# Reordered final norms, context transposes and the last tile's projection, with eight weight remainders on GpSimd

## The diff under test

Five things change. The two norms between the stacks take the tiles in the order of `FINAL_NORMS`: F of tiles 0 and 1, then C0 of both, and so on, where each tile had F and then C0. The context transposes for the second layer (`hcT` 1) move behind `oN` and `doT` of the last tile of the first layer, and the bound for weight splits moves with them. At `hT` B one weight split may be taken ahead and not three. For the last tile of the second layer VectorE writes the hi part itself as it reads the transposes, then the full value and the remainder, and TensorE takes the six products of the hi part before the three with the remainder, for each half of the columns. The eight `yv` remainders are taken by GpSimd.

```diff
+FINAL_NORMS = (("F", 0), ("F", 1), ("C0", 0), ("C0", 1), ("F", 2), ("C0", 2), ("F", 3), ("C0", 3))
...
-    wide = [i for i, (key, _) in enumerate(s) if key in (("wout", "A"), ("wout", "B"), ("hcT", 1))]
+    wide = [i for i, (key, _) in enumerate(s) if key in (("wout", "A"), ("wout", "B"), ("doT", 0, TT - 1))]
...
-                end = n + 3
-            while split < min(n + units - (key[0] in ("Bproj", "BS") or key == ("Aqk", 2, 1) or key[0] == "hcT") + (key[0] == "nq") - (key[:2] == ("gate", "C1")), end):
+                end = n + 1
+            while split < min(n + units - (key[0] in ("Bproj", "BS") or key == ("Aqk", 2, 1) or key in (("hcT", 0), ("doT", 0, TT - 1))) + (key[0] == "nq") - (key[:2] == ("gate", "C1")), end):
...
-    if l == 0:
-        add("vvvv", "hcT", 1)
     before, last = tiles[-2:]
     for half in range(2):
         add("", "yo", l, last, half, 0)
     add("", "oN", l, last)
     add("v", "doT", l, last)
-    if l:
-        add("", "yb", last, 1)
-        add("", "yc", last, 1)
+    if l == 0:
+        add("vvvv", "hcT", 1)
     add("", "yx", l, before)
     add("v", "yo", l, last, 0, 1)
...
+                elif kind == "yv":
+                    half, q = key[1:]
+                    pool.wait_ge(yo_w_hi, yo_ws.index((half, q)) + 1)
+                    cut = slice(2 * q, 2 * q + 2)
+                    nc.gpsimd.tensor_tensor(yo_lo[half][:, cut], slot(chunk_at["yo", 1, half])[:, cut],
+                                            yo_hi[half][:, cut].bitcast(F32), ALU.subtract).then_inc(yo_w_lo, 1)
...
-                        for t in out_tiles(key):
-                            norm_roots("F", t)
-                            if t != TT - 2:
-                                norm_roots("C0", t)
+                        for ph, t in FINAL_NORMS[:5]:
+                            norm_roots(ph, t)
...
+            def final_squares(key, turns):
+
+                for ph, t in turns:
+                    if ph == "F":
+                        evacuated(act, key, out_jobs(key).index((t, 1)))
+                    else:
                         act.wait_ge(x_final, t + 1)
-                        square("C0", t)
+                    square(ph, t)
...
-            def final_norm(t):
+            def final_rows(t):
 
                 dve.wait_ge(rstd_ready, norm_no["F", t])
                 nc.vector.scalar_tensor_tensor(x[:, t], x[:, t], norms["F"][4][:, t:t + 1], fw,
                                                ALU.mult, ALU.mult).then_inc(x_final, 1)
-                norm_scale("C0", t)
...
-                elif kind == "yv":
-                    half, q = key[1:]
-                    dve.wait_ge(yo_w_hi, yo_ws.index((half, q)) + 1)
-                    cut = slice(2 * q, 2 * q + 2)
-                    nc.vector.scalar_tensor_tensor(yo_lo[half][:, cut], slot(chunk_at["yo", 1, half])[:, cut], 1.0,
-                                                   yo_hi[half][:, cut].bitcast(F32), ALU.mult, ALU.subtract).then_inc(yo_w_lo, 1)
...
                     for i, (t, n) in enumerate(out_jobs(key)):
                         cut = x[:, t, n * BANK:(n + 1) * BANK]
                         free(nc.vector.tensor_tensor(cut, full(dve, key, i)[:, :], cut, ALU.add))
-                        if n == 0:
-                            continue
                         if ph == "B":
-                            if t != TT - 2:
-                                final_norm(t)
-                        elif t:
+                            if (t, n) == (1, 1):
+                                final_rows(0)
+                                final_rows(1)
+                                norm_scale("C0", 0)
+                            elif (t, n) == (2, 0):
+                                norm_scale("C0", 1)
+                        elif n and t:
                             norm_scale("B", t - 1)
                     if ph == "A":
                         norm_scale("B", TT - 1)
+                    elif kind == "woutl":
+                        final_rows(TT - 1)
+                        norm_scale("C0", TT - 1)
...
-                    free(mul(v, full(dve, key, 0)[:, 0:3 * P].rearrange("p (f q) -> p f q", f=3), v))
+                    turned = full(dve, key, 0)[:, 0:3 * P].rearrange("p (f q) -> p f q", f=3)
+                    if (l, t) == (1, TT - 1):
+                        hi, lo = row_hi[t % 2][:, 3:6], branch_r[:, 3:6, t * P:(t + 1) * P]
+                        read_by_pe(dve, ("yo", 1, t - 2, 1, 1))
+                        mul(hi, turned, v).then_inc(last_hi, 1)
+                        free(mul(v, turned, v))
...
+                        nc.vector.scalar_tensor_tensor(lo, v, 1.0, hi.bitcast(F32), ALU.mult, ALU.subtract).then_inc(last_lo, 1)
+                    else:
+                        free(mul(v, turned, v))
                 elif kind == "cvT":
                     l = key[1]
                     conv_taps(l, CF * TAPS)
@@ -3054,12 +3065,22 @@
                         claim(pe, ("yo", l, t, half, 1), 0)
                         pe.wait_ge(ln_done, CF * (2 + l))
                         evacuated(pe, ("nPV", l, *neighbour_units()[-1]) if t < TT else ("cPV", l, NH - 1))
-                    else:
+                    elif (l, t) != (1, TT - 1):
                         evacuated(pe, ("doT", l, t))
                     src, tt = (branch if t < TT else cbranch), t % TT
-                    if l:
+                    turned_last = (l, t, piece) == (1, TT - 1, 1)
+                    if turned_last:
+                        pe.wait_ge(last_hi, 1)
+                    elif l:
                         pe.wait_ge(yo_x_lo, yo_xs.index((t, piece)) + 1)
-                    for k in yo_rows(t, piece) if l else ():
+                    for k in yo_rows(t, piece) if turned_last else ():
+                        for m in (yo_hi[half][:, k], yo_lo[half][:, k]):
+                            nc.tensor.matmul(b, row_hi[t % 2][:, k], m, start=False, stop=False)
+                    if turned_last:
+                        pe.wait_ge(last_lo, 1)
+                    for k in yo_rows(t, piece) if turned_last else ():
+                        ins_ = nc.tensor.matmul(b, branch_r[:, k, t * P:(t + 1) * P], yo_hi[half][:, k], start=False, stop=k == 5)
+                    for k in yo_rows(t, piece) if l and not turned_last else ():
```

More of the change, by code:

```diff
@@ L331, in schedule @@
             split += 3
-        if split_jobs(key) or key[0] == "dFp" or key in (("hT", "B"), ("hcT", 0), ("hcT", 1)) or (key[0] == "BS" and key[1] + 1 < BH):
+        if split_jobs(key) or key[0] == "dFp" or key in (("hT", "B"), ("hcT", 0), ("doT", 0, TT - 1)) or (key[0] == "BS" and key[1] + 1 < BH):
             end = min(b for b in (*bounds, heads) if b > n)
@@ L795, in hybrid_stack_kernel @@
         yo_w_hi, yo_w_lo, yo_x_hi, yo_x_lo = (sem(n) for n in ("yo_w_hi", "yo_w_lo", "yo_x_hi", "yo_x_lo"))
+        last_hi, last_lo = sem("last_hi"), sem("last_lo")
         mod_in, gate_row, gate_saved, silu_zero, sums_ready = (sem(n) for n in (
@@ L1106, in hybrid_stack_kernel @@
                 for t in range(norms[ph][2]):
-                    for name in ("F", "C0") if ph == "F" else (ph,):
+                    for name, i in FINAL_NORMS[2 * t:2 * t + 2] if ph == "F" else ((ph, t),):
                         n_tiles += 1
-                        norm_no[name, t] = n_tiles
+                        norm_no[name, i] = n_tiles
         norm_pe, n_tiles = {}, 0
@@ L1478, in _ @@
                             norm_roots("c0", t)
-                        for t in out_tiles(key):
-                            norm_roots("F", t)
-                            if t != TT - 2:
-                                norm_roots("C0", t)
+                        for ph, t in FINAL_NORMS[:5]:
+                            norm_roots(ph, t)
                 elif kind == "xf":
-                    norm_roots("C0", TT - 2)
+                    norm_roots(*FINAL_NORMS[5])
                 elif kind == "woutl":
-                    for t in out_tiles(key):
-                        norm_roots("F", t)
-                        norm_roots("C0", t)
+                    for ph, t in FINAL_NORMS[6:]:
+                        norm_roots(ph, t)
                     pool.wait_ge(x_final, TT)
@@ L1756, in _ @@
                             square("c0", t)
-                        squares_b(key)
+                        final_squares(key, FINAL_NORMS[:5])
                 elif kind == "woutl":
-                    squares_b(key)
+                    final_squares(key, FINAL_NORMS[6:])
                 elif kind == "xf":
-                    act.wait_ge(x_final, TT - 1)
-                    square("C0", TT - 2)
+                    final_squares(key, FINAL_NORMS[5:6])
                 elif kind == "Bproj":
@@ L2222, in _ @@
                 elif kind == "xf":
-                    final_norm(TT - 2)
+                    final_rows(TT - 2)
+                    norm_scale("C0", TT - 2)
```

(7 more changed lines are left out.)

## What the kernel has to compute

```python
def first_block(x, mem, ...):
    for i in range(DEPTH):
        h = rmsnorm(x, norm_w[i])
        ...
        x = x + branch @ w_out[i]
    return rmsnorm(x, final_norm_w)

def _layer(x, xc, ...):                       # twice; the context xc is updated in the first layer only
    h = _rms(x, g_pre) * (1.0 + scale) + shift
    hc = _rms(xc, g_pre) * (1.0 + mod_c[1]) + mod_c[0]
    ...
    a_out = _neighbourhood_attention(...)
    b_out = _diff_merge(_diff_attend(...), subln_g, lam_init)
    c_out = _conformer_conv(cv_a, cv_b, conv_w, conv_b, ln_g, ln_b)
    y = jnp.concatenate([a_out * jax.nn.silu(na_g), b_out * jax.nn.silu(df_g),
                         c_out * jax.nn.silu(cv_g)], axis=-1) @ w_out
    x_new = x + gate * _rms(y, g_post)
    ...
```

## The kernel as it stood

| | |
|---|---|
| time, median of 3 | 1670.2 us (1669.86 to 1672.01) |
| profiled execution's own time | 1673.24 us |
| its span | 1671.5 us |
| mean granted TensorE clock | 0.992 |
| TensorE (PE) busy | 1604.7 us, 96% |
| TensorE weight load (PEld) busy | 1281.7 us, 77% |
| VectorE (DVE) busy | 981.2 us, 59% |
| ScalarE (ACT) busy | 666.7 us, 40% |
| GpSimd (POOL) busy | 137.0 us, 8% |

### One profiled run, no edit

The page is one execution under the profiler, slowest core; times in us unless marked ns, Lnnn a source line. Parts: engine busy times, 40 slices in busy tenths (PEclk is TensorE's granted clock), DMA queues, the critical chain, the costliest instruction groups (busy, mean ns, idle before and its releaser), DMA issues.

```text
span 1671.5 us, 23003 instructions
## 1 busy us (share of the span) xinstructions
PE 1604.7 (96%) x8918; PEld 1281.7 (77%) x8918; DVE 981.2 (59%) x1787; ACT 666.7 (40%) x1324; POOL 137.0 (8%) x192
## 2 busy tenths in 40 slices
PE   6999999999999999998999999989998999999897
PEld 6977777887888888887888778865555887788676
DVE  1346454457466556565447786566665477776774
ACT  3366353414333324363322435244544325433652
POOL 3042010000000000001001000000111011000010
PEclk9999999999999999999999999999999999999999
DMA  8212233435655765452233111221002143213100
GB/s 288 77 44 83 102 141 92 114 82 137 170 156 132 161 171 153 142 127 76 82 111 98 51 51 39 101 100 40 0 26 93 48 160 85 58 39 126 51 14 38
DMA packets 171235, 161.35 MB, mean 97 GB/s; under 512 B 40358, under 2 KB 154264, under 8 KB 171096
## 3 DMA queue, kind: packets, MB, share of 16 engines
q1 hardware_dynamic: 151928, 126.97, 25.8%
q10 hardware_dynamic: 16928, 25.27, 4.6%
q0 software_dynamic: 2272, 7.64, 1.4%
HBM read 149.80 MB, written 11.18 MB: 96 GB/s over the span
## 4 chain that ended last, share of the span: by engine, by line
PE 78%; DVE 12%; ACT 5%; issue 3%; DMA 2%; POOL 0%; SPq 0%; ACTq 0%; POOLq 0%; DVEq 0%
PE psum L2566 44%; PE psum L2537 12%; PE psum L2598 6%; PE psum L3070 5%; PE psum L3068 3%; PE psum L2589 2%; PE psum L2724 2%; PE psum L2647 2%; DVE arena L1984 1%; PE psum L2628 1%; DVE arena L1956 1%; DMA arena<-in_ctx 1%; ACT arena L1851 1%; DVE psum L2404 1%; DVE wring_r L2061 1%
## 5 line engine op out<-in xcount | busy, mean ns | idle before, releaser
L2566 PE MATMUL psum<-hT_r,wring_r 128*128 128x512 f32 x1696 | 573.1, 392 | 8.1 <-DVE arena_r L2101 3.2
L2566 PEld LDWEIGHTS psum<-hT_r,wring_r 128*128 128x128 f32 x1696 | 318.4, 188 | 83.0 <-issue 13.9
L2566 PE MATMUL psum<-arena_r,wring_r 128*128 128x256 f32 (+1 forms) x1360 | 358.1, 332 | 0.0
L1547 ACT ACTIVATE arena<-psum 128x512 f32<-128x512 f32 (+6 forms) x256 | 149.4, 611 | 428.5 <-PE psum L2566 240.1
L2566 PEld LDWEIGHTS psum<-arena_r,wring_r 128*128 128x128 f32 x1360 | 217.9, 190 | 25.0 <-issue 1.1
L2537 PE MATMUL psum<-arena 128*128 128x96 f32 (+9 forms) x1460 | 215.0, 361 | 12.6 <-ACT arena L1888 5.2
L2566 PE MATMUL psum<-arena_r 128*128 128x512 f32 (+1 forms) x720 | 224.2, 349 | 0.0
L2537 PEld LDWEIGHTS psum<-arena 128*128 128x128 f32 (+5 forms) x1460 | 156.2, 186 | 59.1 <-issue 31.6
L2566 PE MATMUL psum<-hT_r,arena_r 128*128 128x512 f32 x448 | 177.6, 397 | 1.2 <-ACT arena L1547 0.9
L2598 PE MATMUL psum<-ident,arena 128*128 128x128 f32 (+3 forms) x1056 | 138.0, 277 | 27.6 <-DMA arena<-in_g_post 9.8
L2598 PEld LDWEIGHTS psum<-ident,arena 128*128 128x128 f32 (+3 forms) x1056 | 118.3, 142 | 49.5 <-issue 16.0
(11 more groups left out here) (229 smaller groups left out, 2006.8 us busy)
## 6 DMA issues: line engine op xcount, KB each, us to landing
wring<-in_w_in_b SPq DMA_DIRECT2D x54, 512.0 KB, 5.9
arena<-in_w_mod ACTq DMA_DIRECT2D x16, 1536.0 KB, 8.4
wring<-in_w_in SPq DMA_DIRECT2D x16, 1536.0 KB, 6.8
wring<-in_w_out SPq DMA_DIRECT2D x8, 2048.0 KB, 8.8
wring<-in_w_in_a SPq DMA_DIRECT2D x5, 1536.0 KB, 6.5
arena<-x_dram SPq DMA_DIRECT2D x3, 2048.0 KB, 13.4
wring<-in_w_in SPq DMA_DIRECT2D x6, 1024.0 KB, 5.7
arena<-ebias_dram SPq DMA_DIRECT2D x144, 32.0 KB, 1.9
```

The costliest lines, as they stand in the source:

```text
L1547: return nc.scalar.activation(out, in_, ACT.Copy, scale=scale)
L2566: ins_ = nc.tensor.matmul(b[0:hi.shape[2], 0:width], w[:, k], v[:, k], start=k + p == 0, stop=(k, p) == (KT - 1, 2))
```

## Expected

TensorE, busy 96% of the span, was taken to bound the kernel. Gains of 4.5 + 2.5 + 1.1 + 0.5 + 0.9 + 0.6 = 10.1 us, less 0.6 us for collisions, gave 1660.7 us, range 1655 to 1666.5 us.

## Timing with the edit

Change in run time: -0.42%.

The changed kernel took 1664.14 us (median of 5, 1661.79 to 1667.18), and the kernel before 1670.51 us beside it (median of 5): a ratio of 0.9958, interval 0.9944 to 0.9972, and 7.0 us less by that ratio. The profiled execution took 1664.14 us with a span of 1662.3 us.

What follows compares the result with a forecast made beforehand.

Steps and rivals of the forecast that it cites:

- GpSimd, forecast as a gain of 1.5 us: Eight remainders leave VectorE for a nearly idle GpSimd: 0.9 us from an attention item's wait, 0.6 us from the clock.
- lateness at the projection: First tile's projection: GpSimd's remainders late by 9.7 us in full, only the norms' 4.5 us stays, 1675.4 us; slower given 0.03.
- a shorter wait at an attention item: Two remainders, 2.35 us, leave VectorE ahead of an item's row maxima; of TensorE's 2.03 us wait 0.9 us counted.
- the clock: Eight score matmuls behind that attention wait, 2.93 us at the lower clock against 1.56 us later; 0.6 us spared by chance.
- unnamed later collisions: Work that collides later, no place named: 0.6 us taken off the summed gains.
- The norms between the stacks: Between the stacks: taking two tiles together overlaps serial round trips of ScalarE, GpSimd and VectorE; 4.5 of 7.2 us.
- The moved context: First layer's last tile: normalization queued behind the context's evacuations, a 3.6 us wait; moving those back returns about 2.5 us.
- One split ahead: Second norm: one weight split taken ahead, worth perhaps 0.5 us.
- The last tile: Last tile: hi part written first leaves only the multiply of a 2.0 us serial wait, worth 1.1 us.

Runs made afterwards that it cites:

- the repeated pair: Changed kernel run again beside the four reorderings alone (remainders back on VectorE), in one series: 1664.6 us and 1662.34 us.

## Looking back

### Why the prediction was right in its range and wrong in one sign

**The outcome and its main cause.** The kernel became faster because four reorderings shorten TensorE's waits; the remainders on GpSimd give about 2 us of it back. The four reorderings alone (the norms between the stacks, the context transposes, the split and the last tile, with the remainders left on VectorE) took 1658.96 and, in a second series, 1662.34 us, ratios of 0.9931 and 0.9936 to the kernel before, 11 us less. The whole change took 1664.14 and, in that second series, 1664.6 us, ratios of 0.9958 and 0.9947; with the remainders alone moved the kernel took 1671.61 us, a ratio of 1.0011 (0.9999 to 1.0022). What the remainders cost is near the noise in each comparison, 1.8 to 5.2 us, and it has the same sign in all. Taken alone, the norms gave a ratio of 0.9988, the moved context 0.9979, and the last tile with the split 0.9957; together 12.7 us, which agrees with the 11 us within the intervals. The forecast was 1660.7 us with a range of 1655 to 1666.5 us: the range held, and the time was 3.4 us above the likeliest value, in part by luck, as the sum below shows.

**GpSimd, forecast as a gain of 1.5 us: wrong in sign.** The forecast took GpSimd to be nearly idle, saw lateness at the projection as the main way in which its remainders could cost time, and counted 0.9 us for a shorter wait at an attention item and 0.6 us for the clock. It took 0.6 us off for unnamed later collisions; that GpSimd's work holds up VectorE's was not in it, and this step failed. The remainders were on time: no projection matmul waited for one. But they hold VectorE up. The two operations of VectorE on the timeline of the kernel before (start, us, what):

```profile
1560.67 0.22 DVE L1997 SCALAR_TENSOR_TENSOR stat<-stat,lam 128x1 f32<-128x1 f32 x1
1560.92 1.02 DVE L2000 SCALAR_TENSOR_TENSOR arena<-arena,stat 128x768 f32<-128x768 f32 x1
```

The same two on the changed kernel's, with GpSimd's first two remainders and TensorE behind them:

```profile
1551.79 4.65 POOL L1457 TENSOR_TENSOR wring_r<-wring,wring_r 128x1024 fp32r<-128x1024 f32 x2 [53.94 <-ACT wring_r L1551]
...
1552.40 0.16 DVE L1998 RECIPROCAL stat<-stat 128x2 f32<-128x2 f32 x1
1552.59 1.57 DVE L1999 SCALAR_TENSOR_TENSOR stat<-stat,lam 128x1 f32<-128x1 f32 x1
1554.20 3.06 DVE L2002 SCALAR_TENSOR_TENSOR arena<-arena,stat 128x768 f32<-128x768 f32 x1
...
1557.31 1.54 PE L2609 MATMUL psum<-ident,arena 128*128 128x128 f32 x6 [2.56 <-DVE arena L2002]
1560.53 5.74 PE L2548 MATMUL psum<-arena 48*128 48x384 f32 x20 [1.68 <-ACT hT L1891]
...
1567.33 1.56 PE L2548 MATMUL psum<-arena 48*128 48x384 f32 x8
```

An operation on one column that takes 0.22 us elsewhere takes 1.57 us and ends at 1554.16 us; GpSimd's first remainder started at 1551.79 us and took 2.35 us, so it ended at 1554.14 us. The scaling of 1.02 us then takes 3.06 us, across the second remainder, which ran until 1556.44 us. VectorE loses 3.4 us there, and TensorE, waiting for the scaling's result, gets a wait of 2.56 us that the kernel before did not have. The 2.03 us wait of the kernel before at an item's scores, of which the forecast counted 0.9 us as gain, is gone in the changed kernel: its last row above has no wait. But the wait is also gone in two traces that keep the remainders on VectorE, those of the second series of the reorderings and of the moved context alone; there, as here, the matmuls ahead of these scores ran at 1.2 GHz and filled the time of the wait. So how much of its going is the work of the move is not shown. The net in TensorE's schedule is a loss of 1.7 us in this pair of traces, 1.5 us with the remainders alone moved and 4.2 us in the repeated pair, the clock's share included; the medians of the repeated pair, five runs each, differ by 2.3 us. With two remainders back on VectorE and six on GpSimd the loss is gone: 1658.01 us against 1658.96 us for all eight on VectorE. In the trace of that kernel the forecast's gain is there: 78 matmuls, from the transposes ahead of the scaling on, took 18.1 us, against 19.9 us with all eight on VectorE and the clock low at the same place, and 21.9 us in the changed kernel. One pair of traces shows this gain; the medians cannot tell it from nothing.

The Trainium skill, "SBUF — State Buffer", "Who interferes with whom", says that GpSimd's only SBUF port pair is the second one of VectorE, that a VectorE instruction with two SBUF inputs contends with a GpSimd instruction that reads SBUF, that this port pair is locked by one engine at a time, and that the order of issue decides which of the two blocks. The trace agrees: the two held operations read two tiles of SBUF each, while reductions from PSUM beside GpSimd's remainders kept their 0.95 us. Where the order of the starts was turned round, with two remainders on VectorE and six on GpSimd, GpSimd's remainder took 3.11 us in place of 2.4 and the scaling beside it kept its 1.02 us.

**Why the first pair, and not the others.** On VectorE the two remainders stood behind the scaling, in program order (at 1563.97 us, the scaling at 1560.92 us). GpSimd has nothing else to do and starts as soon as ScalarE has rounded the first piece, 0.8 us before VectorE's next operation with two SBUF inputs. The later remainders fall beside operations of VectorE that read PSUM, or behind a scaling, with one exception. The fourth holds an operation on 128x4 for 0.93 us in the changed kernel, and TensorE's wait at the transposes just behind it is 0.93 us; in the repeat it is held for 1.90 us and the wait is 1.89 us; with six remainders on GpSimd the two are 0.51 and 0.52 us. With the remainders on VectorE the wait at that place was 0.3 to 2.25 us, so this second hold reaches TensorE, but a net loss from it is not shown.

**The clock there.** The forecast hoped for 0.6 us from a shorter stretch at the lower clock. No trace shows that gain: behind the new wait the granted clock was at 1.2 GHz for 10.2 us in the changed kernel, 10.2 us with only the remainders moved and 13.7 and 3.4 us in the repeat, against 3.4 to 10.2 us, 7.3 us in the mean, in seven traces with at least the first two on VectorE. Twenty matmuls that take 3.07 us at full clock took 5.74 us behind the new wait; but they took 5.63 us in one trace with all remainders on VectorE too, and two of the seven had 10.2 us, so it is not shown that the move makes the clock fall longer.

**The norms between the stacks, forecast at 4.5 us: near, with luck in the working.** Against the profiled execution of the kernel before, TensorE's schedule gains 4.4 us there, both in the changed kernel and with the norms alone: the 3.08 us wait for the additions goes, and one of 1.47 us behind it is 0.60 us. The forecast counted 4.5 of 7.2 us, by putting all 4.1 us of waits on scalings there; only 1.5 us of them stand there, the others at the kernel's start and behind 1300 us. And the 3.08 us was the longest that this wait was in the four traces of the old order, 1.98 us the shortest: the stretch took 29.3 to 30.4 us in those and 26.1 to 26.4 us in six of the new, a gain of 2.9 to 4.2 us (3.3 to 4.2 us without the one trace in which the clock fell there). The medians of the norms alone moved 2.3 us, with an interval of the ratio from 0.9975 to 1.0002; what kept the rest is not shown.

**The moved context, forecast at 2.5 us: near.** The wait of 3.62 us went, and a wait of 2.43 us at the second layer's key projection came, which the prediction had not priced. The schedule still gains 3.0 us. At the same 3.4 us of lower clock the stretch took 53.55 us in the old order and 51.8 to 51.9 us in the new, so 1.7 us come from the order itself; the rest goes with the clock, which was low for 3.4 to 6.8 us in four traces of the old order and for 0 to 3.4 us in six of the new.

**One split ahead, forecast at 0.5 us: too small.** It is 2.3 us at the second norm, and 2.1 us are left behind 20 us more, the same in all six traces of the new order. In two of the four traces of the old one the clock fell there as well and the stretch took 1.5 and 2.8 us more. Two remainders of 1.2 us each had stood on VectorE ahead of the transposes' remainders; TensorE's wait of 3.20 us for these is 0.93 us now.

**The last tile, forecast at 1.1 us: right for the wait, which fell from 2.02 to 0.80 us.** The trace shows 2.8 us, since the products behind the wait also ran at the lower clock before (18 in 5.95 us; 3.4 us at 1.2 GHz). That part is chance as much as effect: of four traces with the old last tile two had the low clock there and took 9.64 and 9.65 us for the last stretch, and two had not and took 8.07 us; all six with the new one took 6.85 us without it. So the order itself gives 1.2 us.

**The sum.** The reorderings were put at 8.6 us and gave 11 us. Apart from the clock they measured 3.3 to 4.2 us for the norms, 1.7 for the context, 2.1 for the split and 1.2 for the last tile, 8.3 to 9.2 us together; what is left of the 11 us goes with the clock in part (1.6 us more at the last tile in two of four old traces) and is otherwise open. So the forecast's sum for them was right in size, though not term by term; the GpSimd part was put at a gain of 1.5 us and gave a loss of about 2 us. Two errors of opposite sign left the total inside the range.

### What to carry to other kernels

Before moving elementwise work from VectorE to an idle GpSimd, list what VectorE does from the moment at which the input of the moved work is ready: GpSimd starts then, not at the old place in VectorE's order, and an operation of VectorE with two SBUF inputs is held until GpSimd's instruction ends, as the 3.06 us in place of 1.02 us show. Price the move by that operation's distance to the next wait of TensorE, and move only pieces that fall beside reads of PSUM: here the first two of eight remainders carried the loss that the medians show, and with the other six alone moved none was measured. Where TensorE is busy 96% of the span, the gain is in its list of waits, and the start of the same matmul in two traces tells what each part gave when the medians, moved by the clock, cannot.

### What was not expected of the hardware

An operation on a single column (128x1) is held as fully as a large one: 0.22 us became 1.57 us beside a GpSimd instruction, and one on 128x4 took 1.08 us in place of 0.15. The following row of the changed kernel shows the latter, while GpSimd works on a remainder until 1572.1 us, and TensorE's wait behind it:

```profile
1571.04 1.08 DVE L1956 TENSOR_TENSOR stat<-stat 128x4 f32<-128x4 f32 x1
...
1572.77 0.55 PE L2609 MATMUL psum<-ident,arena 128*128 128x128 f32 x3 [0.93 <-DVE arena L1956]
```

The kernel before ran between 1666.8 and 1676.55 us in 33 runs of these experiments, with a mean granted clock of 0.988 to 0.994, the longest mostly at its low end. The Trainium skill, "TensorE: Matmul & The Clock Gate", Part 1, names two levels for this clock, 1.2 and 2.4 GHz; the ten traces agree, each with four to eight stretches at the lower one. A change of 0.2% can hide in that: that of the norms alone, 0.9988, did not come clear of none.
